# The steps of an RWKV layer ahead of its recurrence, put into one projection stage

**Profiler page.** One profiled execution on the slowest core, in us unless ns is written; L12 is line 12 of the kernel. 1 busy time (PEld: TensorE's weight loads), 2 busy tenths in 40 slices (PEclk: granted clock), 3 DMA queues, 4 the chain that ended last, 5 costly groups with the idle time before them and its releaser, 6 DMA issues.

```text
span 3197.0 us, 44069 instructions
## 1 busy us (share of the span) xinstructions
PE 3015.0 (94%) x17630; PEld 2601.8 (81%) x17630; DVE 1951.4 (61%) x2341; ACT 1418.6 (44%) x1779; POOL 33.4 (1%) x19
## 2 busy tenths in 40 slices
PE   8998999999899999978888999998999999989998
PEld 6886888889788887857876888887788888988887
DVE  5666666666666666555555566666666665655665
ACT  4455445445544544431211445445544544444443
POOL 0000000000000000000000000000000000000000
PEclk9999999999999999979998999999999999999999
DMA  8644565645465663410000665653465565653662
GB/s 241 196 138 130 167 184 178 191 123 163 141 190 177 189 197 103 138 40 1 1 1 24 196 184 164 194 168 123 145 191 177 173 188 139 201 164 99 204 187 89
DMA packets 614846, 471.50 MB, mean 147 GB/s; under 512 B 41441, under 2 KB 572257, under 8 KB 614708
## 3 DMA queue, kind: packets, MB, share of 16 engines
q1 hardware_dynamic: 610052, 460.01, 48.0%
q10 hardware_dynamic: 4656, 9.56, 0.9%
HBM read 466.63 MB, written 1.84 MB: 147 GB/s over the span
## 4 chain that ended last, share of the span: by engine, by line
PE 78%; DVE 11%; ACT 5%; issue 2%; PEld 1%; PEldq 1%; DVEq 0%; DMA 0%; ACTq 0%; SPq 0%
PE pair_bank L382 25%; PE pair_bank L383 13%; PE pair_bank L531 11%; PE out_banks L395 6%; PE out_banks L397 6%; PE out_banks L396 6%; PE out_banks L531 2%; DVE low L317 2%; DVE mix L2074 1%; ACT high L313 1%; PE pair_bank L1915 1%; PE pair_bank L1928 1%; PEldq L239 1%; DVE h L667 1%; PE pair_bank L1926 1%
## 5 line engine op out<-in xcount | busy, mean ns | idle before, releaser
L317 DVE TENSOR_TENSOR low<-raw,high 128x3072 fp32r<-128x3072 f32 (+2 forms) x328 | 935.2, 2851 | 733.3 <-ACT high L313 730.6
L382 PE MATMUL pair_bank<-x_parts,high 128*128 128x512 f32 x3520 | 1238.9, 394 | 18.2 <-DVE x_parts L715 15.8
L383 PE MATMUL pair_bank<-x_parts,low 128*128 128x256 f32 x3520 | 986.3, 280 | 0.0
L313 ACT ACTIVATE high<-raw 128x3072 fp32r<-128x3072 f32 (+2 forms) x328 | 774.5, 2361 | 309.4 <-PE out_banks L397 193.4
L382 PEld LDWEIGHTS pair_bank<-x_parts,high 128*128 128x128 f32 x3520 | 660.6, 188 | 173.9 <-issue 16.4
L383 PEld LDWEIGHTS pair_bank<-x_parts,low 128*128 128x128 f32 x3520 | 666.1, 189 | 9.2
L422 ACT ACTIVATE sq_scratch<-pair_bank 128x512 f32<-128x512 f32 x220 | 131.7, 599 | 583.1 <-PE pair_bank L383 583.1
L395 PE MATMUL out_banks<-high,hid_h 128*128 128x512 f32 x880 | 348.4, 396 | 4.0 <-DVE hid_l L458 4.0
L396 PE MATMUL out_banks<-low,hid_h 128*128 128x512 f32 x880 | 347.9, 395 | 0.0
L397 PE MATMUL out_banks<-high,hid_l 128*128 128x512 f32 x880 | 347.8, 395 | 0.0
L531 PE MATMUL pair_bank<-x_parts,high 128*128 128x256 f32 (+1 forms) x1232 | 228.2, 287 | 14.0 <-DVE x_parts L715 4.5
(11 more groups left out here) (350 smaller groups left out, 3045.7 us busy)
## 6 DMA issues: line engine op xcount, KB each, us to landing
raw<-in_ffn_w_in_dram SPq DMA_DIRECT2D x352, 512.0 KB
raw<-in_ffn_w_out_dram SPq DMA_DIRECT2D x176, 512.0 KB
raw<-in_ffn_w_dram SPq DMA_DIRECT2D x132, 512.0 KB
raw<-in_w_in_dram SPq DMA_DIRECT2D x32, 1024.0 KB
raw<-in_gla_w_in_dram SPq DMA_DIRECT2D x12, 1024.0 KB
raw<-in_rwkv_w_rkv_dram SPq DMA_DIRECT2D x12, 1024.0 KB
raw<-in_swa_w_qkv_dram SPq DMA_DIRECT2D x10, 1024.0 KB
raw<-in_swa_w_o_dram SPq DMA_DIRECT2D x8, 1024.0 KB
```

Source lines behind the costliest of these rows:

```text
L313: nc.scalar.activation(high[u % SPLIT][:, lo:w], raw[u % RAW][:, lo:w], ACT.Copy).then_inc(high_ready, count)
L317: nc.vector.tensor_tensor(low[u % SPLIT][:, lo:w], raw[u % RAW][:, lo:w], high[u % SPLIT][:, lo:w].bitcast(F32), ALU.subtract).then_inc(we ...
L382: nc.tensor.matmul(o, H[:, w], x_parts[:, k, :], start=(k == 0), stop=False)
L383: last = nc.tensor.matmul(o[:, 0:SEQ], L[:, w], xh[:, k, :], start=False, stop=(k == KB - 1))
```

**Old kernel.**

- time, median of 3: 3198.06 us (3196.98 to 3200.89)
- profiled execution, its own time: 3198.83 us
- its span: 3197.0 us, 44069 instructions
- busy PE, DVE, ACT: 3015.0, 1951.4, 1418.6 us
- chain that ended last: PE 78%, DVE 11%, ACT 5%
- HBM traffic: 147 GB/s over the span

**Task.**

```
xx = pad(u)[:, :-1] - u                                   # u: 256 tokens x 1024
xr, xw, xk, xv, xa, xg = (u + xx * mu[i] for i in range(6))
r = xr @ w_rkv[0];  k = xk @ w_rkv[1];  v = xv @ w_rkv[2]   # 1024 x 1024 each
w = -softplus(-(w0 + tanh(xw @ w1) @ w2)) - 0.5             # w1: 1024 x 64
decay = exp(-exp(w))
a = sigmoid(a0 + (xa @ a1) @ a2)                            # a1: 1024 x 64
g = sigmoid(xg @ g1) @ g2                                   # g1: 1024 x 160
kk = k * k_k, scaled to unit length in each head of 64
k = k * (1 + (a - 1) * k_a)
# recurrence over r, decay, k, v, -kk, kk * a; bonus = sum(r * k * r_k) * v
```

**Patch.** The RWKV mixer now has one crossing that norms and turns u, one projection stage of 16 chunks, and then the recurrence. The two low-rank chunks are multiplied with u, and once more, with weights scaled by `mu` while they are split, with the difference; both go to the same bank. The blends for k, r and v are formed beside the chunks of the projection before. Decay, keys, norms, exponentials and scalings are put beside the chunks of k, r and v, on each engine behind that chunk's own work. The barriers and `warm` products between the old stages are gone. Decay and rates lie in the tails of the raw slots.

```diff
         def split_high(act, u, w, turn=0, lo=0, count=1):
...
+            for at, to, column in scaled_parts(u):
+                ins = nc.scalar.activation(high[u % SPLIT][:, at:to], raw[u % RAW][:, at:to], ACT.Copy, scale=column)
...
         def split_low(dve, u, w, turn=0, lo=0, count=1):
             dve.wait_ge(high_ready, u + 1 + UNROLL * turn)
+            for at, to, column in scaled_parts(u):
+                ins = nc.vector.scalar_tensor_tensor(low[u % SPLIT][:, at:to], raw[u % RAW][:, at:to], column,
+                                                     high[u % SPLIT][:, at:to].bitcast(F32), ALU.mult, ALU.subtract)
...
+    U_AT, D_AT, K_AT, R_AT, V_AT, END = 0, 2, 4, 8, 12, 16
...
+    chunks = low_rank(False) + low_rank(True) + full(1, 1, 0) + full(2, 0, 1) + full(3, 2, 0)
...
+    def beside_pe(e, pe, st, c, x):
+        def lora_products(part):
+            for n in range(KB):
+                last = mm(decay_banks(e, n), lora(e.mix, r)[:, n * P:(n + 1) * P], wa(e.mix, r), start=True, stop=True)
...
+        if (c, x) == (K_AT, 0):
...
+            lora_products(0)
+        elif (c, x) == (R_AT, 0):
+            pe.wait_ge(e.named("rw_squares"), 4)
+            for n in range(KB):
+                last = mm(e.turn_bank[0][0:R_HEADS, 0:SEQ], sel_wide(e.mix)[:, R_HEADS - 2 - 2 * n:2 * R_HEADS - 2 - 2 * n],
+                          rf(e.mix)[:, n, :], start=(n == 0), stop=(n == KB - 1))
...
+        elif (c, x) == (R_AT, 1):
+            pe.wait_ge(e.named("rw_sigmoid"), 2)
+            lora_products(1)
+        elif (c, x) == (R_AT + 3, 0):
+            pe.wait_ge(e.named("rw_norms"), 1)
+            pe.wait_ge(e.named("rw_sigmoid"), 4)
+            for n in range(KB):
+                last = mm(decay_banks(e, n), spread_(e)[:, n * P:(n + 1) * P], norm(e), start=True, stop=True)
...
+        elif (c, x) == (V_AT + 2, 0):
+            pe.wait_ge(e.named("rw_kr"), 1)
+            for t in range(NT):
+                for n in range(R_PAIRS):
+                    last = mm(e.turn_bank[0][:, t * R_HEADS + 2 * n:t * R_HEADS + 2 * n + 2],
+                              T1(e.mix)[:, n, t * P:(t + 1) * P], sel_r(e.mix)[:, n, :], start=True, stop=True)
...
+    def beside_act(e, act, st, c):
...
+        if c == 0:
+            for h in range(2):
+                for k in range(4 * h, 4 * h + 4):
+                    last = s_.activation(uf(e.mix)[:, k, :], e.out_bank[k // 2][:, (k % 2) * SEQ:(k % 2 + 1) * SEQ], ACT.Copy,
+                                         scale=e.columns(st)[:, k:k + 1])
+                last.then_inc(e.named("rw_copied"), 1)
+            for h in range(2):
+                high(0, dx, 1, h)
+        elif c == D_AT:
+            act.wait_ge(e.used, st.u0 + c + 1)
...
+        elif c == D_AT + 1:
+            for h in range(2):
+                high(1, blended, 0, h)
...
+        elif K_AT <= c < R_AT:
+            keys(c - K_AT)
+            if c == K_AT + 1:
+                for h in range(2):
+                    high(2, blended, 1, h)
+            elif c > K_AT + 1:
+                sigmoid(0, c - K_AT - 2)
+        elif c == R_AT:
+            for h in range(2):
+                high(3, blended, 0, h)
+            sigmoid(1, 0)
+        elif c == R_AT + 1:
+            sigmoid(1, 1)
...
+        elif c == R_AT + 2:
+            act.wait_ge(e.named("rw_sigmoid"), 4)
+            for n in range(KB):
+                last = s_.activation(T1(e.mix)[:, n, :], rate(e, n), ACT.Identity, scale=k_a(e.mix)[:, n:n + 1],
+                                     bias=one_ka(e.mix)[:, n:n + 1])
...
+        elif c in (R_AT + 3, V_AT):
+            rises(c - R_AT - 3)
+        elif c in (V_AT + 1, V_AT + 2):
+            falls(c - V_AT - 1)
+    def beside_dve(e, dve, st, c, emptied):
...
+        elif (c, emptied) == (V_AT + 3, False):
+            dve.wait_ge(e.named("rw_falls"), 2)
+            dve.wait_ge(e.named("rw_bonus"), 1)
...
+            v_.scalar_tensor_tensor(ct(A(e)), ct(A(e)), -1.0, EP(e.mix)[:, :, 0:P], ALU.mult, ALU.mult)
+            v_.tensor_tensor(ct(r), ct(r), EP(e.mix)[:, :, 1:P + 1], ALU.mult)
...
-    stages = [Stage("pre", gain=pre_gain), step(turn_pe, turn_act), step(dve=shift_dve, warm=15)] + inputs + [
-              step(pe=both(lora_pe(0), lora_pe(1)), dve=kk_dve),
-              step(act=both(lora_act(0, sw, w0), lora_act(1, af, a0), kk_act)),
-              step(pe=kk_pe, dve=sum_dve), step(act=norm_act, dve=spread_dve, warm=4),
-              step(prep_pe, exp_act, prep_dve, warm=24), step(pe=bonus_pe),
-              step(dve=both(bonus_dve, scale_dve), warm=19),
+    stages = [Stage("pre", gain=pre_gain), Stage("turn", kb=KB),
+              Stage("proj", chunks=chunks, dest="gate", by="act", evac=evac, beside_pe=beside_pe, beside_act=beside_act,
+                    beside_dve=beside_dve, beside_sp=beside_sp),
               step(core_pe, core_act, core_dve), after_step(), step(g_pe, root_act, affine_dve), step(dve=gate_dve, warm=15),
```

More of the change, by code:

```diff
@@ L73, in __init__ @@
         self.k0, self.half = k0, half
+        self.x, self.waits, self.scales = None, None, None
+        self.opens, self.closes, self.spills = True, True, False
         self.feature_major, self.bank, self.evac = feature_major, bank, evac
@@ L113, in build @@
         if st.kind == "proj" and st.dest == "gate":
-            at += st.units
+            at += len([chunk for chunk in st.chunks if chunk.closes])
         st.nth = count.get(st.kind, 0)
@@ L304, in follower, with scaled_parts @@
             return then if then is not None and split_early(then) else None
+        def scaled_parts(u):
+            st = stage_of(u)
+            chunk = st.chunks[u - st.u0] if st.kind == "proj" else None
+            if chunk is None or chunk.scales is None:
+                return []
+            return [(k * chunk.n + lo, k * chunk.n + hi, column(mix)[:, k:k + 1])
+                    for k in range(chunk.kb) for lo, hi, column in chunk.scales]
         def split_high(act, u, w, turn=0, lo=0, count=1):
@@ L493, in bank_before, with emptied_with @@
         def bank_before(st, c):
-            return max([b for b in range(c) if bank_at(st, b) == bank_at(st, c)], default=None)
+            return max([b for b in range(c) if bank_at(st, b) == bank_at(st, c) and st.chunks[b].closes], default=None)
+        def emptied_with(st, c):
+            return st.e0 + len([chunk for chunk in st.chunks[:c + 1] if chunk.closes])
         def proj_pe(pe, st):
-            ah, al = ([part[:, k, :] for k in range(KB)] for part in (xh, xl)) if st.x is None else st.x(env)
             for c, chunk in enumerate(st.chunks):
+                own_x = chunk.x or st.x
+                ah, al = ([part[:, k, :] for k in range(KB)] for part in (xh, xl)) if own_x is None else own_x(env)
                 u, kb, n = st.u0 + c, chunk.kb, chunk.n
@@ L510, in proj_pe @@
                 if st.feature_major if chunk.feature_major is None else chunk.feature_major:
-                    for f in range(max(1, n // P)):
-                        groups.append((bank[0:min(n, P), f * SEQ:(f + 1) * SEQ],
+                    for f in range((n + P - 1) // P):
+                        place = bank[:, f * SEQ:(f + 1) * SEQ]
+                        if chunk.spills and f == 1:
+                            place = turn_bank[bank_at(st, c)][:, 0:SEQ]
+                        groups.append((place[0:min(n - f * P, P), :],
                                        [(W[:, k * n + f * P:k * n + min(n, (f + 1) * P)], xx[k])
@@ L522, in proj_pe @@
                                            for k in range(kb) for xx, W in ((ah, H), (ah, L), (al, H))]))
-                whole = chunk.half is None
+                opens = chunk.opens and chunk.k0 == 0
+                closes = chunk.closes and (chunk.half is None or chunk.k0 > 0)
                 for x, (o, terms) in enumerate(groups):
                     for j, (a, b) in enumerate(terms):
-                        if (c == 0 or chunk.k0 > 0 and chunk.half == 0) and x == 0 and j % 3 == 0:
-                            if st.x_wait is not None:
+                        if (c == 0 or chunk.k0 > 0 and chunk.half == 0 or chunk.waits) and x == 0 and j % 3 == 0:
+                            if chunk.waits is not None:
+                                chunk.waits(env, pe, j // 3)
+                            elif st.x_wait is not None:
                                 st.x_wait(env, pe, chunk.k0 + j // 3)
@@ L530, in proj_pe @@
                                 x_wait(pe, st, chunk.k0 + j // 3)
-                        last = nc.tensor.matmul(o, a, b, start=(j == 0 and (whole or chunk.k0 == 0)),
-                                                stop=(j == len(terms) - 1 and (whole or chunk.k0 > 0)))
+                        last = nc.tensor.matmul(o, a, b, start=(j == 0 and opens), stop=(j == len(terms) - 1 and closes))
                     if x == len(groups) - 1:
@@ L892, in build @@
```

(264 more changed lines are left out.)

48 lines of the change are left out of this document (17 added, 31 removed).

**Estimate beforehand.** No engine was taken to bound the old 191 us stretch for long; in the new stage TensorE's 111 us plus 20 of waits made 131 from 1257, the recurrence 59 us earlier, so 3139 us, range 3120 to 3162.

**After the run.** The kernel now needs 1.7% less time.

| | before | after |
|---|---|---|
| time, median | 3198.3 us (3196.98 to 3200.89, 4 runs) | 3144.06 us (3139.73 to 3149.68, 4 runs) |
| ratio, 95% interval | | 0.983 (0.9817 to 0.984) |
| profiled execution: time, span | 3198.83, 3197.0 us | 3143.74, 3141.9 us |
| busy PE, DVE, ACT | 3015.0, 1951.4, 1418.6 us | 2968.6, 1928.5, 1430.7 us |

A forecast was written before the change was run, and what follows sets the result against it.

The forecast's parts named there:

- the engines took turns in the old stretch: Between u's first transposes and the recurrence's first product, 191 us, TensorE, ScalarE and VectorE alternate; none bounds for long.
- TensorE's floor of 111 us: New stage: 720 weight products 88 us, 32 small float32 products 18, bonus 4.8; 80 us under the old stretch.
- The waits, estimated at 20 us: New stage: TensorE waits in many chunks, for the difference's parts at the start, and for last exponentials and scalings.
- two to four us of beside work: ScalarE, after evacuating a chunk, does this before rounding the weights of the chunk after next, 1.9 us.
- the strongest way to a slower kernel: New stage at the lower clock throughout: 111 us becomes 222, recurrence 40 us later, 3238 us; held unlikely, slower 0.03.
- 131 us from 1257, 3139 us in all: New stage's floor plus 20 us of waits puts the recurrence at about 1388, giving the total time.
- a gain of 59 us: The recurrence's first product, at 1447.0 us before, was to start at about 1388; faster was given 0.95.
- put at 1275.8 us: Start of the old kernel's first weight product, as read from the profile, after u's first transposes at 1256.1 us.

**Why the time was predicted within its range, and which terms were off.**

**Main cause.** The kernel is 54 us faster because its stretch ahead of the recurrence fell from 210.8 to 154.7 us. The traces of before, of after, and of the changed kernel with the tail (decay, keys, norms, exponentials, scalings) put back behind the projections, which took 3170.29 us, split these 56 us:

| stretch, us | before | tail behind | after |
|---|---|---|---|
| feed-forward part's last copy to the first weight product | 32.7 | 16.4 | 16.4 |
| the low-rank chunks | 31.1 | 28.0 | 27.6 |
| projections of r, k, v | 82.4 | 71.8 | |
| decay, keys, norms, exponentials, scalings | 64.6 | 58.1 | |
| the last two together | 147.0 | 129.9 | 110.8 |

First, 16 us at the start. The first weight product follows the first transposes of u by 3.6 us and no longer by 14.2, because products with u itself need neither the difference nor a blend. The other 5.7 us lie ahead of the transposes, which now start behind the first half of the norm and not behind the whole. Second, some 14 us from blends that no longer stand between projections: 10.6 in r, k and v, whose blends are split beside the chunks, and 3 in the low-rank chunks. Third, 19 us by the trace (26 to 29 by the times) because the tail runs beside the chunks, without its barriers. The remaining 6.5 us were saved in the tail even where it stands behind, in seven stages as before. At least half of that goes with the clock, by the windows of the tail's first piece, in the kernel before and in the one with the tail put back:

```profile
1382.35:1393.04 10.69, 9.90 (x32) 7.70 (x32) 2.29 (x1) 0.64 (x3) 0.00 (x0) 0.66 0.32 91
```

```profile
1356.49:1363.65 7.16, 6.42 (x32) 5.32 (x32) 2.29 (x1) 0.60 (x1) 0.00 (x0) 1.00 0.55 149
```

The third is shown by a run that undoes it alone; the others are read from the traces, and none was undone alone. That the engines took turns in the old stretch, so that one engine's work could be put beside another's, was seen rightly. But the tail still costs 39 us beside the chunks (110.8 less 71.8) where it took 58.1 behind them, so only a third of it is hidden.

**TensorE's floor of 111 us.** It was to be 88 us for 720 products with weights at 0.122 us, 18 for 32 small float32 ones, and 4.8 for the bonus, 16 products with two columns each. The products with weights kept their price at full clock (24 in 3.1 us, 48 in 5.95). The small ones took 7.4, 3.6 and 4.6 us and the bonus 3.6, 19.2 in place of 22.8: the small ones had been priced from a row in which the clock was already falling (450 ns on average, where the median of its records is 376 ns).

**The waits, estimated at 20 us.** TensorE was to wait for the difference's parts at the start, a little for the weights of many chunks, and for exponentials and scalings at the end. The waits were 21.8 us: 7.3 for the scaled weights of the products with the difference, 0.8 for a blend's low parts, 7.5 for the weights of five chunks, 6.3 at the end. The forecast gave no size for each place, so the agreement of the sum is in part luck. The reason given for the weights, that ScalarE does its beside work ahead of rounding the weights of the chunk after next, is shown by a run: with that order alone turned round the kernel took 3131.87 us, and these waits went. What TensorE: Matmul & The Clock Gate of the Trainium skill says in "Architectural detail: the array is 16× 32×32, not 1× 128×128", that the queues of ScalarE and VectorE are strictly in order, is what this run shows at work. The forecast's two to four us of beside work name no table load of ScalarE: ahead of the two longest of these waits, 2.0 and 2.9 us, one of 1.28 us stands in its queue before the rounding (at 1335.26 and 1356.17 us).

**The clock, left out of the sum.** This is the step that failed. The forecast took the lower clock for the strongest way to a slower kernel, if it held throughout, and else for nothing. It was neither: the granted clock was 0.56 in the window behind the longest wait, 0.92 on average in k, r and v, 0.50 in the recurrence's first 12 us. The stage took 138.4 us from its first product to the recurrence's: 21.8 of waits, 19.2 of small products, which leaves 97.4 for 720 products that take 87.8 at full clock. Some 10 us are thus the clock's. By the price at full clock, about 5.4 of them lie in the groups right behind the waits of 7.3, 2.0 and 2.9 us, and about 3.8 in two groups of 24 right behind small products, with no wait ahead. With 39 warming products in four of the waits the kernel took 3138.48 us; the clock was full behind these waits and the trace about 8 us shorter, 5.4 of them ahead of the recurrence and the rest in it; the intervals of the two kernels' times overlap. TensorE: Matmul & The Clock Gate of the Trainium skill, in "HAM oscillation — how this bites in real kernels", has a wait for data let the array throttle, so that the next group of products starts cold; the window at 0.56 behind the 7.3 us wait agrees.

**131 us from 1257, 3139 us in all.** The stage was 7 us longer than forecast: 10 us of the clock and 2 more of waits, less 4 of small products priced too high. It also began 4 us earlier than forecast, measured from the feed-forward part's end. Predicted was a gain of 59 us, and 54 came; that it is so near is in part luck, as the last two errors made up for most of the clock.

**A row read wrongly.** The first weight product of the kernel before was put at 1275.8 us, the start of the longest piece of 144 products in the chain. The chain had come to that piece through VectorE; the first chunk's 48 products stood ahead of it, as TensorE's timeline of the kernel before shows:

```profile
1268.89 0.47 PE L531 MATMUL pair_bank<-x_parts,high 128*128 128x256 f32 x2 [0.34 <-DVEq L239]
```

The first transposes of u, put at 1256.1 us, ran at 1254.7; the row at 1256.1 is their second group. The sum did not use the product's time.

**What to carry to other kernels.**

Work put beside the chunks of a projection is paid for where it stands in an engine's queue ahead of what the next chunk needs: put the next chunk's preparation first, then the beside work (12 us here). Price a wait of TensorE twice, as the wait and as the products behind it that may run at the lower clock: they did behind the waits of 7.3, 6.3, 2.9 and 2.0 us, and not behind the shorter ones. Where a low-rank product can be split into a part that needs only the plain input, start with that part (about 10 us here, read from the traces).

**What the runs showed of the hardware.**

A clock that falls without a long wait: behind a wait of only 2.0 us the next 24 products took 4.63 us in place of 3.1; with four warming products put into that wait they took 3.13 at full clock. It also fell with no wait directly ahead. Behind the eight small products that spread the norms, which read 16 partitions, a chunk's 24 products took 5.21 us in the kernel after, 4.96 in the kernel that rounds weights ahead of the beside work, and 4.29 in the one with warming products. Behind the bonus's 16 products with two columns each they took 4.43 us in the kernel after, but 2.98 at full clock in the kernel that rounds weights first, so the small products do not decide it alone; what does stays open. Windows of the kernel after:

```profile
1340.00:1343.00 3.00, 1.89 (x10) 1.90 (x11) 2.96 (x4) 3.00 (x7) 0.00 (x0) 0.74 0.23 58
...
1379.00:1382.00 3.00, 3.00 (x16) 3.00 (x15) 3.00 (x3) 0.00 (x0) 0.00 (x0) 0.50 0.68 178
```

Windows of the kernel that rounds weights first, behind the norms' products and behind the bonus:

```profile
1342.89:1347.87 4.98, 4.98 (x26) 4.98 (x27) 2.48 (x4) 0.00 (x1) 0.00 (x0) 0.58 0.30 115
...
1366.05:1369.05 3.00, 3.00 (x26) 3.00 (x27) 2.67 (x3) 0.00 (x0) 0.00 (x0) 1.00 0.88 339
```

Rounding the scaled low-rank weights in 24 small instructions took ScalarE 6.46 us for 2304 columns in all, where 2048 columns in one instruction take 1.9 us. The first 16 of them, 3.9 us, and VectorE's 16 low parts behind them, 3.2 us, make up the 7.3 us wait ahead of the products with the difference:

```profile
1265.08 6.46 ACT L325 ACTIVATE high<-raw,mix 128x64 fp32r<-128x64 f32 x24
```

VectorE: DVE Perf Modes of the Trainium skill, in "The TRN2 errata — SBUF-src ops pay a fixed extra latency per instruction", says that ScalarE and VectorE pay a fixed latency for each instruction, so that many small tiles pay it each time; these rows agree, though the small instructions also take their scale from a column, which the large one does not.
